# A hybrid attention and recurrent block on eight cores: unsplit float32 products at the end, roots with scale and bias, and new orders on every engine

## The chip, the cores and the metric

The kernel runs on all eight cores of one Trainium2 chip, as one launch and without any exchange between the cores. Each core computes 128 rows of the output. The cores 0 to 3 are on one die, the cores 4 to 7 on the other. The metric is the device time in microseconds (us) of the slowest core.

## The reference

One layer of a streaming encoder, on 1024 tokens of 1024 channels, all in float32:

```python
h = rms_norm(x, pre_norm_w)
z = h @ w_in + b_in              # 9 parts: q, k, v, f_logit, gate_a, x_r, gate_r, mg_a, mg_r
# attention: 16 heads of 64, logit = q.k/8 + c_t - c_s for s <= t, c = cumsum(log_sigmoid(f_logit))
y_a = (attention(q, k, v, log_f) * silu(gate_a)) @ w_branch_a
# recurrence: causal depthwise convolution of 4 taps, then two gates r, i by 16 blocks of 64x64
xc = conv(x_r); r = sigmoid(xc @ rg_wa + rg_ba); i = sigmoid(xc @ rg_wx + rg_bx)
a = exp(-8 * r * softplus(-lam)); h_t = a_t * h_(t-1) + sqrt(1 - a_t^2) * (i_t * xc_t)
y_r = (h_t * silu(gate_r)) @ w_branch_r
m = sigmoid(mg_a) * y_a + sigmoid(mg_r) * y_r
out = x + rms_norm(m @ w_out, post_norm_w)
```

## The kernel before, in words

Core c owns the tokens 128c to 128c+127. Its input is rolled so that its own tokens are always the last of eight token tiles (`OWN`); what stands before the first token is padding, which a mask row (`valid`) sets to zero and an additive row (`pad_mask`) takes out of the attention. Keys, values and the recurrence need all tokens, so every core computes them for all of them; queries, gates, merge gates and the output are for the own tile only.

**Split products.** A weight w is copied by ScalarE to `w_hi` in a reduced format (f32r, which the array multiplies in one pass), and VectorE computes `w_lo` = w - `w_hi`; activations are split in the same way. A product is then three f32r products: hi with hi, hi with lo, lo with hi. Weights come as slabs of 128x1024 (512 KB), 81 of them in front of W_out, by SyncE's queue, into a ring of six buffers (`w_lo_f`, the same memory as `w_lo`), and `w_hi` has five. Slab n is loaded when slab n-6 has been used (`s_used`), copied by `slab_hi` (L520) on ScalarE and subtracted by `slab_lo` (L1078) on VectorE. W_out (eight slabs) is loaded by `load_w_out` (L297), 1 MB at a time, into the memory of the activations' low part, which is free by then.

**Stages.** (1) Eight token tiles: `x_squares` (ScalarE, sum of squares), `x_mean` (VectorE, /1024 and + epsilon), `x_root` (ScalarE), `x_rstd` and `x_normed` (VectorE, the latter also multiplies by the pre-norm weight `pre_b`, which TensorE spreads over the partitions in `spread_pre_w`, L1930, and `copy_pre_w` brings to SBUF), `turn_x` (TensorE, eight transposes), `h_high` and `h_low`; behind each tile the first quarter of the values (`values_first`). (2) For each of eight channel tiles: x_r and k (`tile_part`), convolution, gates, decay, scan, two heads of scores, softmax and product with the values; between them, as filling, the `chunk` products for the own tile and the other quarters of the values. (3) Tail: `branch` (L1945) multiplies the gated states by eight slabs of `wr` into the banks `ps_a` and the gated heads by eight slabs of `wa` into `ps_b`; `merge_r` and `merge_a` weigh and add them to m; `turn_m` transposes m, `m_high` and `m_low` split it, `w_out` (L1971) multiplies it by W_out, and the post-norm and the residual follow.

**Orders.** Each engine has its own list of calls, written out by hand, and each call waits on semaphores for what it reads or overwrites. Nothing is planned at run time: an engine that waits in one call delays all the calls behind it. Lists: SyncE (L315 and on), GpSimd (L486), ScalarE (L739), VectorE (L1342), TensorE (L1982). GpSimd issues the small loads: the recurrence's gate weights (`gate_weights`, one buffer), the mask, the rows of c that stand beside the keys (`key_rows`), and it multiplies i by x (`ix_product`). `keys_other_half` (ScalarE's queue) copies half of the keys to the other 64 partitions by DMA; `scores` waits for it.

The products of the last slab of each branch, in the kernel before:

```python
if kt == CT - 1:
    pe.wait_ge(s_ulo, 3 if name == "wr" else 4)
whi, wlo = slab(FIRST[name, kt])
for p, (z, w) in enumerate(((u_hi, whi), (u_hi, wlo), (u, whi))):
    for b in range(2):
        last = mm(dst[:, cols], z[:, kt, :], w[:, cols], ...)
```

## Time and profile before

| | us |
|---|---|
| median of 3 runs | 497.71 |
| lowest and highest run | 493.58 and 510.48 |
| the profiled execution, slowest core | 497.96 |
| span of its slowest core (core 1), from the first to the last instruction | 496.2 |
| spans of the other seven cores | 487.7 to 492.7 |

The page of the profile tells one core of one execution. Part 1 gives each engine's busy time and share of the span (PE is TensorE's products, PEld its weight loads, DVE VectorE, ACT ScalarE, POOL GpSimd, SP SyncE; a q behind the name is the engine's queue of instructions or DMA issues). Part 2 cuts the span into 40 slices, with the busy tenths of each engine in every slice. Part 5 lists groups of instructions: line, engine, operation, what is written and read, count, busy us in all, mean ns of one, then the engine's idle time before them and what ended it. In a timeline row the bracket holds the idle time of the engine before the instruction and what released it; a bracket is missing where the engine was not idle. The granted clock is a share of 2.4 GHz.

### The profile page before, as it was taken

The numbers are of one execution on the slowest core, as the hardware profiler recorded it, in microseconds if no ns is written. First come the engines' busy times: TensorE is split into PE (matmuls) and PEld (weight loads), VectorE is DVE, ScalarE is ACT, GpSimd is POOL, SyncE is SP. The second block draws the span as 40 slices with busy tenths as digits, with TensorE's granted clock in tenths as the row PEclk, the third lists the DMA queues.
The fourth block names the chain that finished last, engine by engine and source line by source line (L and its number), as shares of the span: only waits on it lengthen the run. The fifth ranks groups of instructions, "written<-read, shape, count | busy, mean of one in ns | idle before, by whom it ended". The sixth has DMA issues, their size and how long they took to land.

```text
span 496.2 us, 6448 instructions; the slowest of 8 cores (487.7 to 496.2 us)
## 1 busy us (share of the span) xinstructions
PE 458.2 (92%) x2460; PEld 387.6 (78%) x2460; DVE 349.0 (70%) x448; ACT 320.0 (64%) x391; POOL 46.1 (9%) x57
## 2 busy tenths in 40 slices
PE   3499999899999999999999999999999999988685
PEld 0499887678877899888887998887889988767454
DVE  2688867747976855785794637787893379799693
ACT  2784637774878568557861585589463936987561
POOL 3000030102002010200210020000300200100000
PEclk9999999979999999999989999999999999998959
DMA  7922317841490111314821302168111121779901
GB/s 214 279 100 87 127 44 217 271 123 44 120 291 20 43 51 22 106 46 132 227 70 47 85 7 89 42 162 261 53 40 26 28 87 44 223 225 292 337 28 42
DMA packets 17469, 58.88 MB, mean 119 GB/s; under 512 B 2749, under 2 KB 2749, under 8 KB 17438
## 3 DMA queue, kind: packets, MB, share of 16 engines
q1 hardware_dynamic: 14482, 51.98, 33.5%
q10 hardware_dynamic: 1436, 4.28, 3.5%
q0 software_dynamic: 1520, 2.21, 1.7%
q8 instruction: 20, 0.33, 0.3%
q14 instruction: 11, 0.09, 0.1%
HBM read 53.87 MB, written 0.72 MB: 110 GB/s over the span
## 4 chain that ended last, share of the span: by engine, by line
PE 74%; DMA 13%; DVE 4%; ACT 4%; issue 3%; POOL 1%; DVEq 0%; ACTq 0%; POOLq 0%
PE ps_a L1760 16%; PE ps_b L1760 14%; DMA w_lo_f<-in_slabs 7%; PE ps_x L1837 5%; PE ps_x L1839 5%; PE ps_x L1838 5%; PE ps_s L1917 3%; DMA k_hi<-k_hi 3%; PE ps_a L1979 3%; PE ps_x L1882 3%; DMA gw_raw<-in_gate_w 2%; PE ps_a L1898 2%; PE ps_s L1866 2%; PE ps_a L1785 1%; PE ps_a L1783 1%
## 5 line engine op out<-in xcount | busy, mean ns | idle before, releaser
L1081 DVE TENSOR_TENSOR w_lo<-w_lo_f,w_hi 128x1024 fp32r<-128x1024 f32 (+2 forms) x81 | 98.4, 1221 | 12.3 <-ACT w_hi L525 12.1
L525 ACT ACTIVATE w_hi<-w_lo_f 128x1024 fp32r<-128x1024 f32 (+2 forms) x81 | 83.4, 1044 | 23.2 <-DMA w_lo_f<-in_slabs 18.1
L1837 PE MATMUL ps_x<-w_hi,h_hi 128*128 128x256 f32 x192 | 54.6, 284 | 0.0
L1838 PE MATMUL ps_x<-w_lo,h_hi 128*128 128x256 f32 x192 | 54.3, 283 | 0.0
L1839 PE MATMUL ps_x<-w_hi,h_lo 128*128 128x256 f32 x192 | 54.3, 283 | 0.0
L1760 PE MATMUL ps_a<-h_hi,w_hi 128*128 128x512 f32 x128 | 42.3, 413 | 0.0
L1760 PE MATMUL ps_b<-h_hi,w_hi 128*128 128x512 f32 x128 | 40.6, 399 | 0.0
L1760 PE MATMUL ps_a<-h_lo,w_hi 128*128 128x512 f32 x128 | 40.5, 398 | 0.0
L1760 PE MATMUL ps_a<-h_hi,w_lo 128*128 128x512 f32 x128 | 40.4, 398 | 0.0
L1760 PE MATMUL ps_b<-h_lo,w_hi 128*128 128x512 f32 x128 | 39.8, 392 | 0.0
L1760 PE MATMUL ps_b<-h_hi,w_lo 128*128 128x512 f32 x128 | 39.7, 391 | 0.0
L1837 PEld LDWEIGHTS ps_x<-w_hi,h_hi 128*128 128x128 f32 x192 | 36.8, 192 | 0.7 <-DVE p_t L1265 0.4
L1838 PEld LDWEIGHTS ps_x<-w_lo,h_hi 128*128 128x128 f32 x192 | 36.8, 192 | 0.4
L1839 PEld LDWEIGHTS ps_x<-w_hi,h_lo 128*128 128x128 f32 x192 | 36.8, 192 | 0.0
L484 POOL TENSOR_TENSOR i_t<-i_t,xc 128x1024 f32<-128x1024 f32 x8 | 19.5, 2437 | 175.7 <-ACT i_t L703 175.6
L730 ACT ACTIVATE p_t<-ps_x 128x512 fp32r<-128x512 f32 x32 | 18.7, 595 | 26.0 <-PE ps_x L1882 21.0
L1207 DVE SCALAR_TENSOR_TENSOR xc<-xpad,prm,xc 128x1024 f32<-128x1024 f32 x24 | 31.7, 1319 | 3.8 <-ACT xc L685 3.5
L1253 DVE TENSOR_REDUCE mx<-ps_s 128x1 f32<-128x1024 f32 x16 | 19.5, 1221 | 20.9 <-PE ps_s L1868 20.8
L1265 DVE TENSOR_TENSOR p_t<-ps_x,p_t 128x512 fp32r<-128x512 f32 x32 | 21.7, 684 | 10.7 <-ACT p_t L730 10.6
L1760 PEld LDWEIGHTS ps_a<-h_lo,w_hi 128*128 128x128 f32 x128 | 24.8, 193 | 5.4
L1760 PEld LDWEIGHTS ps_a<-h_hi,w_lo 128*128 128x128 f32 x128 | 24.7, 193 | 5.4
L1760 PEld LDWEIGHTS ps_b<-h_hi,w_lo 128*128 128x128 f32 x128 | 24.2, 189 | 5.2
(256 smaller groups left out, 1036.0 us busy)
## 6 DMA issues: line engine op xcount, KB each, us to landing
w_lo_f<-in_slabs SPq DMA_DIRECT2D x78, 512.0 KB, 5.2
k_hi<-k_hi ACTq DMA_DIRECT2D x16, 256.0 KB, 5.8
h_lo_f<-in_slabs SPq DMA_DIRECT2D x4, 1024.0 KB, 11.8
xc<-in_x SPq DMA_DIRECT2D x2, 512.0 KB, 6.8
p_t_f<-in_x SPq DMA_DIRECT2D x2, 512.0 KB, 20.2
merge<-in_b_merge POOLq DMA_DIRECT2D x2, 512.0 KB, 4.7
w_lo_f<-in_slabs SPq DMA_DIRECT2D x2, 408.0 KB, 7.6
xpad<-in_x SPq DMA_DIRECT2D x1, 512.0 KB, 3.4
```

The source lines that it names most:

```text
L484: nc.gpsimd.tensor_tensor(i_t[:, :], i_t[:, :], xc[:, :], ALU.mult).then_inc(s_ix, 1)
L525: nc.scalar.activation(w_hi[:, m % RING_HI, 0:width(m)], w_lo_f[:, m % RING_LO, 0:width(m)], ACT.Copy).then_inc(s_whi, 1)
L730: nc.scalar.activation(p_t[:, 4 * g:4 * g + 4, 0, :], four(turned_bank(g)), ACT.Copy).then_inc(s_phi, 1)
L1081: nc.vector.tensor_tensor(w_lo[:, m % RING_LO, 0:width(m)], w_lo_f[:, m % RING_LO, 0:width(m)], w_hi[:, m % RING_HI, 0:width(m)].bitcast(f ...
L1207: nc.vector.scalar_tensor_tensor(xc[:, :], xpad[:, j:j + SEQ], par(f"tap{j}", i), xc[:, :], ALU.mult, ALU.add).then_inc(s_conv, 1)
L1253: nc.vector.tensor_reduce(mx[:, u:u + 1], ps_s[:, :], AX.X, ALU.max).then_inc(s_max, 1)
L1265: nc.vector.tensor_tensor(p_t[:, 4 * g:4 * g + 4, 1, :], four(turned_bank(g)), p_t[:, 4 * g:4 * g + 4, 0, :].bitcast(f32), ALU.subtract).t ...
L1760: last = mm(dst[:, b * BANK:(b + 1) * BANK], w[:, cols], h[:, kt, b * BANK:(b + 1) * BANK], start=(kt == 0 and p == 0), stop=(kt == KT - 1 ...
L1837: mm(dst, h_hi[:, kt, tok], whi[:, cols], start=(kt == 0), stop=False)
L1838: mm(dst, h_hi[:, kt, tok], wlo[:, cols], start=False, stop=False)
L1839: last = mm(dst, h_lo[:, kt, tok], whi[:, cols], start=False, stop=(kt == KT - 1))
L1882: last = nc.tensor.transpose(turned_bank(g)[:, t * P:(t + 1) * P], probs[:, b * P:(b + 1) * P], ident[:, :])
```

## The change

W_out's halves are exchanged in place: `load_w_out(g)` brings slab pair (2g + 4) mod 8, so the places 0 to 3 hold W_out's slabs 4 to 7, which are split, and the places 4 to 7 its slabs 0 to 3, which are not. The last slab of `wr` and of `wa` and the first half of W_out are multiplied as they came, float32 by float32, one product for three; `last_u_high`, `last_u_low`, four `w_out_lo`, two `w_out_hi`, one m_high and one m_low fall away. `merge_r` goes by bank. The roots of the pre-norm take their scale (1/1024) and bias (epsilon) in ScalarE's instruction; `x_mean` falls away, and the two steps of `out_variance` become one that doesn't wait for the second bank's squares. `zero_pad` waits for the first transposes. All five lists have new orders.

```diff
+                def branch_raw(name, b):
+                    n = FIRST[name, KT - 1]
+                    dst, u = (ps_a, gate_r_f) if name == "wr" else (ps_b, gate_a_f)
+                    if b == 0:
+                        pe.wait_ge(s_ur if name == "wr" else s_ua, CT)
+                        pe.wait_ge(w_in_sem[n % RING_LO], 16 * (n // RING_LO + 1))
+                    cols = slice(b * BANK, (b + 1) * BANK)
+                    mm(dst[:, cols], u[:, CT - 1, :], w_lo_f[:, n % RING_LO, cols], start=False, stop=True).then_inc(s_last, 1)
...
+                def w_out_raw(b, kt):
+                    cols = slice(b * BANK, (b + 1) * BANK)
+                    if kt == 0:
+                        pe.wait_ge(s_yam, b + 1)
+                        pe.wait_ge(s_mhi, 1)
+                    pe.wait_ge(s_wo_in[2 + kt // 2], 16)
+                    mm(ps_a[:, cols], m_raw[:, kt, :], wo_raw[:, W_OUT_SPLIT + kt, cols], start=(kt == 0), stop=False)
...
-                    act.wait_ge(s_var, k + 1)
-                    nc.scalar.activation(st8[:, 2, k:k + 1], st8[:, 1, k:k + 1], ACT.Sqrt).then_inc(s_std, 1)
+                    act.wait_ge(s_eps, 1)
+                    act.wait_ge(s_ss, k + 1)
+                    nc.scalar.activation(st8[:, 2, k:k + 1], st8[:, 0, k:k + 1], ACT.Sqrt, scale=1.0 / D, bias=eps).then_inc(s_std, 1)
```

SyncE's list, the start and the tail:

```diff
-                load_pre_w()
                 load_x(0)
                 load_x(1)
+                load_pre_w()
                 load("v", 0, 0)
                 load("v", 0, 1)
+                load("v", 0, 2)
                 load_x(2)
...
                 load("wa", 1)
-                load_x_own()
                 load("wa", 2)
                 load("wa", 3)
                 load("wa", 4)
-                load_w_out(0)
                 load("wa", 5)
                 load("wa", 6)
                 load("wr", 7)
+                load_w_out(0)
+                load("wa", 7)
                 load_w_out(2)
-                load("wa", 7)
-                load_post_w()
                 load_w_out(3)
                 load_w_out(1)
+                load_x_own()
+                load_post_w()
```

GpSimd's list: `small_loads` stands ahead of `constants`; `load_merge_bias` moves from the start to behind `gate_weights(4)`; `key_rows(1)`, `key_rows(4)` and `key_rows(6)` now stand behind `ix_product(0)`, `ix_product(4)` and `ix_product(5)`.

ScalarE's list begins in this way, before and after:

```python
# before
x_squares(0); x_squares(1); gate_w_hi(0); slab_hi("v", 0, 0); x_root(0); x_root(1); slab_hi("v", 0, 1)
x_squares(2); copy_pre_w(); h_high(0); slab_hi("v", 0, 2)
# after
first_root(); x_squares(0); x_root(0); x_squares(1); x_root(1); copy_pre_w(); slab_hi("v", 0, 0)
h_high(0); slab_hi("v", 0, 1); gate_w_hi(0); slab_hi("v", 0, 2); h_high(1); x_squares(2)
```

TensorE's list, around the first scores, around the scores of head 8, and the end:

```diff
                 spread_pre_w()
                 turn_x(0)
+                turn_x(1)
                 values_first(0, 0, False, 0)
...
-                chunk("ga", 0, 0, 5)
+                chunk("ga", 0, 0, 2)
                 turn_chunk("gr", 0)
-                chunk("ga", 0, 5, 8)
+                chunk("ga", 0, 2, 8)
+                tile_part("xr", 1, 0, 3)
+                turn_chunk("ga", 0)
+                tile_part("xr", 1, 3, 4)
                 scores(0)
-                turn_chunk("ga", 0)
-                tile_part("xr", 1, 0, 5)
...
+                gates(4, 0)
                 values(2, 1, 0, 1)
...
+                gates(4, 1)
                 values(2, 1, 1, 0)
                 values(2, 1, 1, 1)
-                gates(4, 0)
                 values(2, 2, 0, 0)
-                gates(4, 1)
                 values(2, 2, 0, 1)
-                scores(8)
                 values(2, 2, 1, 0)
                 values(2, 2, 1, 1)
+                scores(8)
...
-                branch("wr", 7)
-                branch("wa", 7)
+                branch_raw("wr", 0)
+                branch_raw("wa", 0)
+                branch_raw("wr", 1)
                 turn_m(0)
+                branch_raw("wa", 1)
+                w_out_raw(0, 0)
+                w_out_raw(0, 1)
                 turn_m(1)
+                w_out_raw(1, 0)
...
```

Five more `w_out_raw` follow there, then `w_out(b, kt)` for kt from 4 to 7, both banks in turn. VectorE's list in the tail: `w_out_lo(0)` and `last_u_low("r")`, which stood ahead of `heads_gated(7)`, are gone from there; behind it come `merge_r(0)`, `merge_a(0)`, `merge_r(1)`, `merge_a(1)`, `m_low()` and the four `w_out_lo`, where `slab_lo("wr", 7)`, `slab_lo("wa", 7)` and `last_u_low("a")` stood ahead of the merges.

## Rows read from the trace of the kernel before

**Rows 1.** The page: its head, parts 1, 2 and 5 (columns as told above)

```profile
span 496.2 us, 6448 instructions; the slowest of 8 cores (487.7 to 496.2 us)
...
PE 458.2 (92%) x2460; PEld 387.6 (78%) x2460; DVE 349.0 (70%) x448; ACT 320.0 (64%) x391; POOL 46.1 (9%) x57
...
PE   3499999899999999999999999999999999988685
...
L484 POOL TENSOR_TENSOR i_t<-i_t,xc 128x1024 f32<-128x1024 f32 x8 | 19.5, 2437 | 175.7 <-ACT i_t L703 175.6
```

**Rows 2.** Spans and mean granted clock: two cores, one die

```profile
core 1: 496.2 us, clock 0.973
...
core 4: 487.7 us, clock 0.994
...
die 1 (median of its cores): 490.0 us, clock 0.991
```

**Rows 3.** Timeline of core 1, the start: start us, length us, engine, instruction [idle, releaser]

```profile
2.31 3.75 PE L1935 MATMUL ps_s<-merge,half 1*128 1x512 f32 x4 [2.31 <-DMA merge<-in_pre_w]
...
6.82 1.06 ACT L643 ACTIVATE k_hi<-xc 128x1024 fp32r<-128x1024 f32 x1 [1.15 <-DMA xc<-in_x]
...
13.42 0.42 ACT L695 ACTIVATE gw_hi<-gw_raw 128x256 fp32r<-128x256 f32 x1 [5.45 <-DMA gw_raw<-in_gate_w]
...
14.63 1.28 ACT L647 ACT_TABLE_LOAD   x1
...
16.36 1.28 DVE L1141 SCALAR_TENSOR_TENSOR xpad<-xpad,st,ps_s 128x1024 f32<-128x1024 f32 x1
...
17.78 1.94 PE L1927 MATMUL ps_a<-ident,xpad 128*128 128x128 f32 x8 [11.72 <-DVE xpad L1141]
...
17.94 1.00 ACT L571 ACTIVATE merge<-ps_s 128x1024 f32<-128x1024 f32 x1
...
20.84 0.59 PE L1815 MATMUL ps_x<-w_hi,h_hi 128*128 128x272 f32 x1 [1.11 <-ACT h_hi L652]
```

**Rows 4.** Timeline of core 1 around the first scores

```profile
92.10 0.53 ACTq L668 DMA_DIRECT2D k_hi<-k_hi  x1
...
100.12 0.79 PE L1866 MATMUL ps_s<-k_hi,q_st 128*128 128x512 f32 x1 [2.75 <-DMA k_hi<-k_hi]
```

**Rows 5.** Windows of core 1: length, busy us (instructions) by engine, clock, DMA share, GB/s

```profile
100.00:105.00 5.00, 4.88 (x14) 3.78 (x15) 1.78 (x2) 2.40 (x3) 0.00 (x0) 0.50 0.81 259
...
450.00:460.00 10.00, 8.91 (x40) 6.92 (x39) 9.49 (x11) 6.83 (x8) 0.00 (x0) 0.95 0.91 278
...
470.00:480.00 10.00, 7.39 (x21) 5.08 (x22) 8.30 (x11) 7.48 (x9) 0.00 (x0) 0.58 0.21 84
```

**Rows 6.** Timeline of core 1, the tail

```profile
461.50 1.21 DVE L1296 TENSOR_TENSOR h_lo<-h_lo_f,h_hi 128x1024 fp32r<-128x1024 f32 x1
...
464.81 0.28 DVE L1282 TENSOR_TENSOR gate_a_f<-half,gate_a_f 128x128 f32<-128x128 f32 x1
...
468.07 1.06 ACT L525 ACTIVATE w_hi<-w_lo_f 128x1024 fp32r<-128x1024 f32 x1 [4.41 <-DMA w_lo_f<-in_slabs]
...
470.64 0.74 PE L1961 MATMUL ps_b<-w_hi,v_st 128*128 128x512 f32 x2 [2.58 <-DVE gate_a L1292]
...
472.88 0.69 DVE L1307 TENSOR_TENSOR merge<-ps_b,merge 128x512 f32<-128x512 f32 x1 [0.27 <-PE ps_b L1961]
...
474.44 1.09 PE L1968 MATMUL ps_x<-ident,merge 128*128 128x128 f32 x4 [1.60 <-DVE merge L1310]
...
490.00 0.39 PE L1979 MATMUL ps_a<-h_hi,p_t 128*128 128x512 f32 x1
```

**Rows 7.** Timeline of core 4, the tail

```profile
460.11 0.28 DVE L1282 TENSOR_TENSOR gate_a_f<-half,gate_a_f 128x128 f32<-128x128 f32 x1
...
481.62 0.39 PE L1979 MATMUL ps_a<-h_hi,p_t 128*128 128x512 f32 x1
```

**Rows 8.** The chain of waits of core 1: start us, length us, what

```profile
64.72 10.88 PE ps_b L1760 x48
```

More of the change, by code:

```diff
@@ L1960, in branch @@
                             cols = slice(b * BANK, (b + 1) * BANK)
-                            last = mm(dst[:, cols], z[:, kt, :], w[:, cols], start=(kt == 0 and p == 0), stop=(kt == KT - 1 and p == 2))
+                            last = mm(dst[:, cols], z[:, kt, :], w[:, cols], start=(kt == 0 and p == 0), stop=False)
                     last.then_inc(s_used, 1)
@@ L2098, in _ @@
                 values(1, 0, 0, 1)
+                pv(3, 0)
                 values(1, 0, 1, 0)
-                pv(3, 0)
                 values(1, 0, 1, 1)
+                values(1, 1, 0, 0)
+                pv(3, 1)
+                values(1, 1, 0, 1)
                 gates(2, 0)
-                values(1, 1, 0, 0)
-                values(1, 1, 0, 1)
-                pv(3, 1)
-                gates(2, 1)
                 values(1, 1, 1, 0)
                 values(1, 1, 1, 1)
+                gates(2, 1)
                 values(1, 2, 0, 0)
+                scores(4)
                 values(1, 2, 0, 1)
```

1024 lines of the change are left out of this document (496 added, 528 removed).

## The prediction

> **What bounds the kernel now.** I read the page first, then the spans of the cores, then timelines where the page shows TensorE less than full. The page: TensorE is busy for 92% of the span, and the tenths show where it is not: the first two slices, one dip near slice 8 and the last five [rows 1]. From 106 to 430 us it has next to no idle time, so in that middle nothing is to be won that doesn't take products away, and this change takes none away there. The cores: core 1 is the slowest at 496.2 us with a mean granted clock of 0.973; the median of die 1 is 490.0, and core 4 needs 487.7 at 0.994 [rows 2]. The metric is that of the slowest core, so some 6 us of it are one core's own, most of them its lower clock, on top of what all cores share. The profiled execution took 497.96 us, 1.8 more than its longest span; the median of the runs shown is 497.71, so the sum below can be set against either.
>
> Three places hold idle time that all cores share.
>
> The start [rows 3]: the second token tile is in at 6.8, yet the first root comes after 14.6. In ScalarE's list the copy of the gate weights stands ahead of it, and sits idle for 5.45 us until 13.42 for its DMA; then a slab and a table load of 1.28 follow, then the root, the scaling at 16.36, the transposes at 17.78, and the first product of the values at 20.84.
>
> The first scores [rows 4]: the copy of half the keys is issued at 92.10 and lands at 100.1; TensorE stands for 2.75 us. For the next 5 us the granted clock is 0.50, that is 1.2 in place of 2.4 GHz, and in them twice the time is paid for each product [rows 5].
>
> The tail: in 450 to 460 VectorE is busy for 9.49 of 10 us while TensorE is not full [rows 5]: it splits a slab in 1.2 us. Then [rows 6] the last slab of wa lands only at 468.07, is copied (1.06), split, and its products start at 470.64. The merges (0.69 each) and the transposes follow, and W_out's last product starts at 490.00. The granted clock is 0.58 in 470 to 480 [rows 5]. On core 4 the same stretch, from the last gating of the heads to the last product, from start to start takes 481.6 - 460.1 = 21.5 us, on core 1 490.0 - 464.8 = 25.2 [rows 6, 7]. I put the difference down to the clock.
>
> **The change part by part.** Start. The root follows the squares at once and the gate weights' copy is behind the tiles. What limits next is `spread_pre_w`: the 4 KB row of the weight is now issued behind two tiles. Before, it was in at 2.31 and the product with it took 3.75 us [rows 3]. If it lands with the second tile at 6.8, it is spread at 10.6. Then: first scaling 1.28 to 11.9; `copy_pre_w` 1.00 to 12.9; second scaling 1.28 to 14.2; transposes of the second tile, which now stand ahead of the values, up to 1.94 to 16.2. Slabs, `h_high` and their low halves run beside these. The first values start at 16.3 in place of 20.84: -4.5. The other bound is a row that overtakes the tiles: spread by about 6.8, the same three steps from 6.8 end at 12.3: -8.5. I take the first, because the row is in the same queue as the tiles and that queue was full: before, it stood first and was in at once.
> By the Trainium skill, page "DMA: Bandwidth & Descriptors", section "Queues, rings and completion order", each DMA engine takes descriptors of a queue in ring order; by that the row waits behind the tiles, which gives the first value, and no run here shows it yet.
> `x_mean` (eight tiny ones) was hidden by VectorE's other work and brings nothing of its own. `small_loads` ahead of the constants delays the identity by some 1 us, needed at 12: nothing. The merge bias loads (1 MB) leave the start for the middle, behind two pairs of gate weights and the key rows on GpSimd, some 30 us ahead of their use: nothing. ScalarE's first call now issues the parameters' DMA and loads the root's table while it would wait for the first tile anyway. `zero_pad`'s new wait, for transposes that are over long before, holds nothing back.
>
> First scores. They now stand behind four eighths of x_r, each of six products of 0.227 us (48 in 10.88 [rows 8]), 5.4 us. The copy's wait of 2.75 is covered. Its slab, though, is split no earlier, and I leave about 0.9 of a wait there. The five cold microseconds go too and give back 2.5. Core 1: -2.75 + 0.9 - 2.5 = -4.4; a core that stayed at full clock: about -2.
>
> Tail. VectorE's work ahead of the last gating loses `w_out_lo(0)`, 1.21 [rows 6], and the small low half of the last tile, about the 0.28 of the gating, and nothing is added: the gating, which ended at 465.1, ends at 463.6. The 1.5 MB that stood ahead of the last slabs in the DMA queue are moved behind, and the slabs need no copy and no split. An unsplit product of 512 columns: two took 3.75 us in the start [rows 3], 1.88 each. At 1.2 GHz that is four passes of 512 columns (1.71) and the fill; at 2.4 GHz four passes are 0.91 by 10.88/48. Bounds 0.91 and 1.88; I take 0.85 to 0.91, as the waits that I find ahead of them (up to 1.3) are under the 2.58 that half clock followed. Against three split ones (0.68) that is dearer: ten products (twelve, of which the two of wr hide in the wait for the gating) cost 2 us more on TensorE. The chain: gating done 463.6, raw product of wa 464.5, two merges of 0.69 to 466.0, transposes (half of 1.09) 466.6, raw wa of the other bank 467.5, two raw of W_out 469.2 (m's copy and the second bank's merges lie beside them), transposes 469.8, six raw 474.9, 24 split products 5.4 to 480.3. Split halves of W_out are ready in time: four of 1.2 from 471. W_out's last slabs must land by 471. Before, all loads together ended by about 472 (a DMA share of 0.21 in 470 to 480 [rows 5]); now 1 MB of them, the residual's tile and the post-norm's weight, come behind W_out, so it is tight but enough, and those two are needed only at 480. The last product ended at 490.4: -10.1 on core 1, of which 1.5 come ahead of the gating. On core 4 the chain from the start of the gating to the end of the last product was 21.9 and would be 16.7 + 0.3: -4.9 - 1.5 = -6.4.
> The end: `out_variance`'s two small steps leave the path, -0.3.
>
> The middle's new orders. No products go, so they can't win more than the few waits of about 1 us. They can lose: `key_rows(4)` now stands behind `ix_product(4)` on GpSimd (2.44 us [rows 1]), which waits for a sigmoid behind `gates(4, 1)`; behind it wait `scores(8)`, with six value parts between, 6 x 1.36 = 8.2 us. Product 2.4 and a landing as long as the worst that the trace has for such a copy, 8.0 [rows 4], would give a wait of over 2; with a quick landing none. `queries_one(5)` is tight ahead of `scores(10)` in the same way. I put +2 for the middle, between 0 and +6.
>
> **Sum.** Core 1: 497.96 - 4.5 - 4.4 - 10.1 - 0.3 + 2 = 480.7, if it keeps full clock everywhere. A median core: 490.0 - 4.5 - 2 - 6.4 - 0.3 + 2 = 478.8. The slowest of eight is now 6.2 above die 1's median; with two of the three places gone after which its clock fell I leave 5: 483.8, with the 1.8 outside the span 485.6. I predict **485.5 us**.
>
> **The rivals.**
> 1. The forecast, 485.5: chance 0.52.
> 2. The waits move and the array stays cold in the tail. Raw products at 1.88 add ten times 1 us to the chain, or the middle's +6 comes with a cold stretch behind it. For: on core 1 half clock followed both idle times of over 2.5 us [rows 4 to 6], and the new chain has TensorE waiting three times, by up to 1.3, around the first raw products. Against: each of these is shorter than those two. 485.5 + 4 to + 8: about 491. Chance 0.32.
> 3. The row of the pre-norm's weight lands early, and the start gives 4 more: 481.5. Chance 0.10.
> 4. Slower than before: key rows behind products on GpSimd. A wait of `scores` for them costs its length and the cold stretch behind it; by rows 4 and 5 that is 2.75 + 2.5 = 5.3 for each place. Heads 2, 8 and 12 are the three places where the order changed so; with a wait at each, 15.9 us are lost where I have +2, and the sum is 485.5 + 13.9 = 499.4, over the 497.96 of before. It decides from the third wait on; below that the change stays ahead. Past 2% slower it gets only with two more such waits, at the heads where GpSimd is late in turn: 510. Against it: 8.2 us of products stand in between. Chance 0.06.
>
> The range takes in 3 on its low side and most of 2, with the middle's +6 and a fully cold W_out on the high side: **477 to 494**. A measurement of this kernel can tell about 2% from no change: faster than 487.8 is faster. 0.47 of 1's 0.52, 3 and 0.05 of 2 give 0.62; the rest of 1 and 2 and half of 4 lie within 2%, 0.35; slower 0.03.
>
> **What the profile of the changed kernel would show.** First product of the values near 16.3 on TensorE, a table load no longer between squares and root; if `spread_pre_w` starts near 2 to 3, step one was too small. The first scores with less than 1 us of idle time and a granted clock of 1.00 behind them. No DMA wait ahead of the raw products; two instructions for each of them, 0.43 us each; m's first transposes some 3 us behind the gating, W_out's last product 17 behind it. Wrong would be the forecast if scores of heads 8, 10 or 12 wait for a DMA or for GpSimd, if the window of the raw products shows a granted clock near 0.5, or if W_out's last pair lands after 471.

## The result, and the profile after

The changed kernel takes 475.2 us (median of four, the lowest 473.0) where the kernel before took 496.9 in the same session: a ratio of 0.957, 95% interval 0.949 to 0.965, and in a second measurement 0.958 (0.955 to 0.961). That is 21 us faster. The forecast was 485.5, the range began at 477.0: the direction was right, the gain (21 us for 12) nearly twice what I had summed to. (Ratios and their intervals leave out executions in which one die ran slower as a whole; where a median below lies far above its ratio, it holds such executions.)

The page of the profiled execution, its slowest core being core 3:

```profile
span 471.2 us, 6391 instructions; the slowest of 8 cores (465.5 to 471.2 us)
...
PE 448.3 (95%) x2448; PEld 377.1 (80%) x2448; DVE 336.1 (71%) x432; ACT 300.1 (64%) x374; POOL 46.4 (10%) x57
...
PE   3899998999999999999999999999999999988985
...
PEclk9999999999999999999999999999999999999998
```

The start's second tenth has gone from 4 to 8, the 8 of slice 8 has gone and one stands in slice 7, and one of the tail's low tenths, the 6, has become a 9 [rows 1]. The spans by core:

```profile
core 3: 471.2 us, clock 0.997
...
die 0 (median of its cores): 469.0 us, clock 0.997
die 1 (median of its cores): 468.0 us, clock 0.997
```

No core's granted clock fell while it had products in this execution; the slowest is 2 to 3 above the medians, where it was 6 [rows 2]. The start, on core 3 (start us, length us, engine, instruction, idle time before and what ended it):

```profile
7.82 3.75 PE L1907 MATMUL ps_s<-merge,half 1*128 1x512 f32 x4 [7.82 <-DMA merge<-in_pre_w]
...
11.69 1.28 DVE L1134 SCALAR_TENSOR_TENSOR xpad<-xpad,st,ps_s 128x1024 f32<-128x1024 f32 x1 [2.83 <-PE ps_s L1907]
13.06 1.03 ACT L575 ACTIVATE merge<-ps_s 128x1024 f32<-128x1024 f32 x1 [2.38 <-DVE xpad L1134]
...
13.11 1.94 PE L1899 MATMUL ps_a<-ident,xpad 128*128 128x128 f32 x8 [1.54 <-DVE xpad L1134]
14.19 1.28 DVE L1134 SCALAR_TENSOR_TENSOR xc<-xc,st,merge 128x1024 f32<-128x1024 f32 x1 [1.15 <-ACT merge L575]
...
15.53 1.97 PE L1899 MATMUL ps_b<-ident,xc 128*128 128x128 f32 x8 [0.48 <-DVE xc L1134]
```

The row of the pre-norm's weight is the releaser, as step one had it: in at 7.8 (6.2 to 7.8 on the eight cores), spread at 11.6, and the first product of the values starts at 17.1 here and between 15.3 and 16.8 on the other cores (before: 20.5 to 21.4). On seven of the eight cores the row landed between the first tile and the second, 0.4 to 1.4 us ahead of the second. The tail, same core:

```profile
448.81 1.02 PE L1925 MATMUL ps_a<-w_lo_f,gate_r_f 128*128 128x512 f32 x2
...
450.57 0.63 PE L1947 MATMUL ps_x<-ident,merge 128*128 128x128 f32 x4 [0.74 <-DVE merge L1300]
451.03 1.02 PE L1925 MATMUL ps_b<-w_lo_f,gate_a_f 128*128 128x512 f32 x2
...
452.52 1.95 PE L1956 MATMUL ps_a<-h_lo_f,p_t_f 128*128 128x512 f32 x4 [0.47 <-DMA h_lo_f<-in_slabs]
...
454.75 5.32 PE L1956 MATMUL ps_a<-h_lo_f,p_t_f 128*128 128x512 f32 x12
...
457.51 1.91 ACT L612 ACTIVATE h_hi<-h_lo_f 128x2048 fp32r<-128x2048 f32 x1 [1.96 <-DMA h_lo_f<-in_slabs]
...
459.50 0.80 PE L1963 MATMUL ps_a<-h_hi,p_t 128*128 128x512 f32 x1
...
465.15 0.39 PE L1963 MATMUL ps_a<-h_hi,p_t 128*128 128x512 f32 x1
```

An unsplit product of 512 columns is two instructions. Their starts lie 0.43 us apart, twelve take 5.32 us, so a product costs 0.87, within the forecast's 0.85 to 0.91. From the last gating (447.5) to the start of the last product there are 17.7 us here; before, 21.5 on core 4 and 25.2 on core 1 [rows 6, 7].

**One measure for all runs.** To see where the 21 us came from I take TensorE's lateness: the time t, less the full-speed cost of all products that started before t. That cost is the distance between two starts at full speed in these traces: 0.227 us for 512 columns [rows 8], 0.125 for 272, 0.120 for 256, 0.109 for a transpose of 128, 0.43 for each instruction of an unsplit product. It doesn't depend on the order of the products. Worked out from the timelines, median of the eight cores, with the mean times of three milestones of the tail:

| lateness at, us | 20 | 50 | 115 | 250 | 300 | 400 | first product of the branches | last gating | last product |
|---|---|---|---|---|---|---|---|---|---|
| before | 17.4 | 20.4 | 26.4 | 30.0 | 33.2 | 35.8 | 433.0 | 462.5 | 484.8 |
| changed | 13.5 | 13.6 | 15.8 | 17.5 | 17.9 | 18.8 | 415.4 | 444.9 | 462.3 |
| changed, second measurement | 13.8 | 14.0 | 15.8 | 18.2 | 18.6 | 20.2 | 416.0 | 445.9 | 464.0 |
| before + start | 13.6 | 13.8 | 19.3 | 23.2 | 25.1 | 27.2 | 424.9 | 454.6 | 477.1 |
| before + first scores | 17.4 | 21.1 | 24.2 | 26.5 | 28.5 | 30.4 | 428.0 | 457.7 | 480.3 |
| before + middle | 17.4 | 20.5 | 26.4 | 30.1 | 30.4 | 32.7 | 429.4 | 462.2 | 484.8 |
| before + tail | 17.4 | 21.0 | 27.3 | 32.5 | 34.8 | 36.5 | 433.6 | 464.1 | 481.6 |
| before + middle + tail | 17.4 | 20.2 | 26.8 | 31.3 | 31.5 | 33.7 | 431.0 | 460.7 | 478.6 |
| changed, start undone | 17.4 | 20.7 | 23.3 | 25.7 | 26.1 | 27.5 | 423.3 | 452.6 | 470.8 |
| changed, first scores undone | 13.4 | 13.6 | 19.0 | 22.6 | 23.0 | 23.8 | 420.4 | 449.7 | 467.3 |
| changed, middle undone | 13.8 | 14.0 | 16.3 | 18.9 | 20.8 | 22.9 | 420.6 | 450.5 | 468.5 |
| changed, tail undone | 13.5 | 13.5 | 15.4 | 17.3 | 17.5 | 19.5 | 416.1 | 448.5 | 471.0 |

Each row is one execution, and the two of the changed kernel differ by 1.4 us at 400. Between before and changed, the start (to 50 us) won 6.8, the first scores (50 to 115) 3.8, the middle (115 to 400) 6.4, and what follows 5.5. Next to the terms of the sum for a median core (4.5, 2, a cost of 2, 6.4), the first three are too small by 2.3, 1.8 and 8.4, the last too large by 0.9. Part of the middle's 6.4 is not the change's: near 247 to 263 us the cores of die 0 were granted 0.81 in this execution of the kernel before (rows below). From 115 to 400 us the lateness of a core of die 1 rose by 7.4 on the mean before and by 3.2 after, which leaves 4.2 for the middle. Two small tables of core 4, which is on die 1, show waits of the middle (what TensorE waited for from 115 to 400 us: us in total, times, longest). The kernel before:

```profile
PE ps_x L1882 <- DVE probs L1261: 1.8, 2, 0.9
PE ps_s L1866 <- ACT i_t L703: 1.1, 1, 1.1
PE ps_s L1917 <- ACT xpad L699: 0.8, 1, 0.8
```

The changed kernel:

```profile
PE ps_s L1838 <- ACT i_t L705: 0.6, 1, 0.6
PE ps_a L1732 <- DVE w_lo L1077: 0.3, 1, 0.3
```

In all, TensorE was idle there for 1.7 to 5.1 us on a core before and for 0.0 to 1.0 after. These rows told me the places; the experiments test them.

### The profile page after: what moved, and what is told of

Read it like the earlier page. It is cut to its first block, busy times and chain, and to the rows that moved or that the text cites. A ratio compares the mean times of both kernels' runs of the same rounds, so it can differ in the third digit from the quotient of the medians.

```text
span 471.2 us, 6391 instructions; the slowest of 8 cores (465.5 to 471.2 us)
## 1 busy us (share of the span) xinstructions
PE 448.3 (95%) x2448; PEld 377.1 (80%) x2448; DVE 336.1 (71%) x432; ACT 300.1 (64%) x374; POOL 46.4 (10%) x57
## 4 chain that ended last, share of the span: by engine, by line
PE 86%; DMA 9%; DVE 2%; issue 1%; ACT 1%; DVEq 0%; SPq 0%; ACTq 0%
PE ps_a L1732 19%; PE ps_b L1732 19%; PE ps_x L1809 5%; DMA w_lo_f<-in_slabs 5%; PE ps_x L1810 5%; PE ps_x L1811 5%; PE ps_s L1889 4%; PE ps_x L1854 3%; DMA h_lo_f<-in_slabs 3%; PE ps_a L1870 2%; PE ps_a L1940 2%; PE ps_s L1838 2%; PE ps_s L1839 2%; PE ps_a L1956 2%; PE ps_a L1755 1%
## 5 line engine op out<-in xcount | busy, mean ns | idle before, releaser
L1077 DVE TENSOR_TENSOR w_lo<-w_lo_f,w_hi 128x1024 fp32r<-128x1024 f32 (+2 forms) x79 | 94.5, 1210 | 14.8 <-ACT w_hi L529 14.6
L529 ACT ACTIVATE w_hi<-w_lo_f 128x1024 fp32r<-128x1024 f32 (+2 forms) x79 | 81.1, 1043 | 25.2 <-DMA w_lo_f<-in_slabs 15.0
L1732 PE MATMUL ps_a<-h_hi,w_hi 128*128 128x512 f32 x128 | 40.7, 399 | 0.8 <-DVE w_lo L1077 0.8
L732 ACT ACTIVATE p_t<-ps_x 128x512 fp32r<-128x512 f32 x32 | 18.8, 592 | 21.7 <-PE ps_x L1854 19.6
L725 ACT ACTIVATE probs<-ps_s,ngm 128x1024 f32<-128x1024 f32 x16 | 17.8, 1114 | 22.0 <-DVE ngm L1249 20.1
L1201 DVE SCALAR_TENSOR_TENSOR xc<-xpad,prm,xc 128x1024 f32<-128x1024 f32 x24 | 30.7, 1278 | 1.6 <-ACT xc L687 1.4
L1247 DVE TENSOR_REDUCE mx<-ps_s 128x1 f32<-128x1024 f32 x16 | 19.5, 1221 | 16.8 <-PE ps_s L1840 16.8
## 6 DMA issues: line engine op xcount, KB each, us to landing
h_lo_f<-in_slabs SPq DMA_DIRECT2D x4, 1024.0 KB, 13.6
xc<-in_x SPq DMA_DIRECT2D x2, 512.0 KB, 12.6
```

Source lines behind the costliest of these rows:

```text
L529: nc.scalar.activation(w_hi[:, m % RING_HI, 0:width(m)], w_lo_f[:, m % RING_LO, 0:width(m)], ACT.Copy).then_inc(s_whi, 1)
L725: nc.scalar.activation(probs[:, :], ps_s[:, :], ACT.Exp, scale=SCALE, bias=ngm[:, u:u + 1], accum_out=rs[:, u:u + 1]).then_inc(s_exp, 1)
L732: nc.scalar.activation(p_t[:, 4 * g:4 * g + 4, 0, :], four(turned_bank(g)), ACT.Copy).then_inc(s_phi, 1)
L1077: nc.vector.tensor_tensor(w_lo[:, m % RING_LO, 0:width(m)], w_lo_f[:, m % RING_LO, 0:width(m)], w_hi[:, m % RING_HI, 0:width(m)].bitcast(f ...
L1201: nc.vector.scalar_tensor_tensor(xc[:, :], xpad[:, j:j + SEQ], par(f"tap{j}", i), xc[:, :], ALU.mult, ALU.add).then_inc(s_conv, 1)
L1247: nc.vector.tensor_reduce(mx[:, u:u + 1], ps_s[:, :], AX.X, ALU.max).then_inc(s_max, 1)
```

## The experiments

My reading after the two traces was: each of the four parts wins, the middle too. The main rival was the forecast's own step (the new orders of the middle cost 2). The undone part is always the lists of all engines in that stretch, with everything else as in the changed kernel.

**1. The start undone.**

```diff
+load_pre_w()            # SyncE: the row first again
 load_x(0)
 load_x(1)
-load_pre_w()
...
 x_squares(0)            # ScalarE: as before from here to slab_hi("k", 0)
 x_squares(1)
+gate_w_hi(0)
+slab_hi("v", 0, 0)
 x_root(0)
```

> The changed kernel with its start put back: on every engine the order of before up to TensorE's first product of head pair 0's keys (the gate weights' copy and split ahead of the roots, the pre-norm row first in the queue, the merge bias loads early); the roots stay scaled. Changed kernel: 475.2. The prediction's step (the start is worth 4.5): 479.7. My reading of the two traces since (the stage of the token tiles won another 2.5 us between 20 and 50 us): 482.2. Rival (TensorE's later stages wait less when the start is late, so most of it is given back): under 478.

481.9 us, ratio 0.971 (0.968 to 0.974). Beside 0.9574, the mean of the changed kernel's two ratios, the start is worth 0.0136 of 496.5, that is 6.8 us, not 4.5. Such a difference has an interval of 2 to 3 us to either side. The roots stay scaled here, and the first values come at 20.7 to 22.7, no sooner than before: the new orders win the time, not the roots. The timeline of core 4 shows the part I had not counted:

```profile
18.15 1.94 PE L1899 MATMUL ps_a<-ident,xpad 128*128 128x128 f32 x8 [12.13 <-DVE xpad L1134]
...
21.20 0.59 PE L1787 MATMUL ps_x<-w_hi,h_hi 128*128 128x272 f32 x1 [1.11 <-ACT h_hi L654]
21.60 0.43 PE L1788 MATMUL ps_x<-w_lo,h_hi 128*128 128x272 f32 x1
...
23.86 0.43 PE L1788 MATMUL ps_x<-w_lo,h_hi 128*128 128x272 f32 x1
24.09 1.91 PE L1899 MATMUL ps_b<-ident,xc 128*128 128x128 f32 x8
...
27.70 0.29 PE L1788 MATMUL ps_x<-w_lo,h_hi 128*128 128x272 f32 x1
```

The first values' products start 0.23 us apart, half speed, and 0.12 apart only from a point between 23.7 and 28.4 on the eight cores. In the changed kernel that point comes at 15.1 to 19.4, at most 2.6 us behind the first of them (before: 4 to 6 behind). The profile's clock row shows 1.00 in this stretch in all these kernels; the spacing of the products shows the half speed, the row doesn't. The trace's first record of the clock lies where the full spacing begins (24.4 us on core 1 of the kernel before, 17.5 on core 3 of the changed one); ahead of it there is no record.

**2. The first scores undone.**

> The changed kernel with the orders of before on ScalarE, VectorE, GpSimd and TensorE between the first keys (50 us) and the scores of heads 2 and 3 (about 130 us), so that the first scores stand right behind the gate chunk again. Changed kernel: 475.2. The prediction's step (worth 2 on a core at full clock, 4.4 with the half clock stretch): 477.2 to 479.6. My reading since (80 to 130 us holds small waits besides the one for the keys' copy, 4 to 6 us together): 479.2 to 481.2. Rival (the wait is real but the middle absorbs it, since the other engines run ahead): no more than 1, 476.2.

483.6 us, ratio 0.976 (0.973 to 0.979): 9 us, more than any theory had. The cores lost 4 where expected, and 2 to 5 more between 250 and 300. I had put back GpSimd's old order as far as the key rows of pair 4, next to a TensorE order that doesn't go with it. With that seam mended:

> As the run before it with the orders of before between the first keys and the scores of heads 2 and 3, but with GpSimd's list put back only up to the gate weights of pair 2; the one of before had GpSimd's order of before up to the key rows of heads 8 and 9, and lost 2 to 6 of its 8 us between 250 and 300 us, behind those rows. Changed kernel: 474.3 to 475.2. The prediction's step: 477.2 to 479.6. My reading (4 to 6 us between 80 and 130): 479 to 481. Rival (the seam on GpSimd was not the cause): 483.6 again.

479.4 us, ratio 0.966 (0.961 to 0.971): 4.2 us. That is near the forecast's upper value, 4.4, which it had kept for a core with a half clock stretch; seven of the eight cores here kept full clock.

**3. The middle undone.** Three runs, since the first two were wrong at their seams.

```diff
 gates(4, 1)             # TensorE, one of the places
-values(2, 1, 1, 0)
-values(2, 1, 1, 1)
-values(2, 2, 0, 0)
 values(2, 2, 0, 1)
-values(2, 2, 1, 0)
-values(2, 2, 1, 1)
 scores(8)
+values(2, 2, 1, 0)
+values(2, 2, 1, 1)
```

> The changed kernel with the orders of before on ScalarE, VectorE, GpSimd (from the gate weights of pair 5 on) and TensorE from the scores of heads 2 and 3 to the last split branch slab. Changed kernel: 475.2. The prediction's step (the new orders of the middle cost 2, bounds 0 to 6): 473.2, as low as 469. My reading since (they win 2 to 4, because the middle of before had many waits of a few tenths that the page's tenths do not show, and half clock stretches near 250 to 300 us on some cores): 477.2 to 479.2. Rival (they neither win nor cost): 475.2.

492 us and more, slower than any theory. The timeline of core 4 shows why:

```profile
277.40 2.34 POOL L488 TENSOR_TENSOR i_t<-i_t,xc 128x1024 f32<-128x1024 f32 x1 [24.86 <-ACT i_t L705]
...
279.69 1.07 POOL L484 DMA_DIRECT2D k_lo<-c_scratch  x2
...
282.55 0.77 PE L1838 MATMUL ps_s<-k_hi,q_st 128*128 128x512 f32 x1 [4.97 <-issue]
```

GpSimd's product waits for a sigmoid, the key rows behind it are issued at 279.7, and the scores of head 8 stand for 5.0 us; the products behind them start 0.21 apart until 286.4. That is rival 4's mechanism, made by my mixture of two lists (the changed GpSimd order with the old TensorE order), and its price is what the rival took, 5.3, and more. The changed kernel itself avoids it by moving the scores back by two more value parts.

> As the first run with the middle's order of before, but GpSimd too has its order of before from the gate weights of pair 3 on, so that the key rows of heads 8 and 9 stand ahead of pair 4's product again, as before. In the first run they stood behind it, and the scores of head 8 waited 5.0 us for them at half clock behind. Changed kernel: 474.3 to 475.2. The prediction's step (the new orders cost 2, bounds 0 to 6): 473.2, as low as 469. My reading (they win 2 to 4): 477 to 479. Second theory (the old middle's order is only tolerable with the waits of the old start in front: TensorE comes sooner now and runs into each engine's lateness, so the old order gives the start's gain back): 482 or more, with waits of 2 us and more ahead of scores and transposes of the probabilities. Rival (all of the loss was the seam on GpSimd): 475.

ratio 0.974 (0.967 to 0.982). The middle itself now cost little, and near 442 us, at the last heads, stands a wait of 5.9: again a seam:

```profile
447.86 1.19 PE L1870 MATMUL ps_s<-p_t,v_st 128*128 128x256 f32 x4 [5.87 <-DVE half L1266]
```

> The changed kernel with the middle's order of before once more, both seams mended: GpSimd has its order of before from the gate weights of pair 3 on, and TensorE goes over to the changed order right after the first slab of wa. In the run before, TensorE's old order asked for the last heads' products ahead of halves that ScalarE's changed list copies only behind the last slab, a wait of 5.9 us that neither kernel has. Changed kernel: 474.4. The prediction's step (the new orders cost 2, bounds 0 to 6): 472.4, as low as 468. My reading (they win 2 to 4): 476.5 to 478.5. Second theory (the old order gives the start's gain back): 481 or more.

481.1 us, ratio 0.966 (0.960 to 0.973): 4.3 us, with nearly 4 to either side. By the table, 2 to 3 of them are lost by 300 us and 3 to 4 by 400. In the profiled execution two cores of die 0 were granted 0.81 from 444 us on; the median span of die 1, which was not, is 472.5, and 468.0 and 469.2 in the changed kernel. The forecast's step (they cost 2) is refuted; the theory that the old order gives the start's gain back (481 or more where the changed kernel has 474.4, that is 6.6) is not needed, but lies within the interval.

**4. The tail undone.**

> The changed kernel with the tail of before: last slabs of both branches and all of W_out split, the merges, the load order at the end and the two-step variance as before. Changed kernel: 475.2. The prediction's step (6.7 on a core at full clock, 10.4 where the clock falls): 481.9, or 485.6 if a core falls. My reading since (the tail from the last gating took 18.1 where 21.5 was before, and 1.5 come ahead of it): 480.1 to 481 at full clock. Rival (the tail's gain is nearly all the clock, since unsplit products cost TensorE as much as the splits cost VectorE): the stretch from the last gating to the last product is 21 on every core with full clock in its windows, 478 or less.

ratio 0.972 (0.969 to 0.975): 7.3 us. From the last gating to the last product 22.5 us in place of 17.4 (means of eight cores), 5.1. The rest, 3 us, lies ahead of the gating: from the first product of the branches to the last gating 32.4 in place of 29.5. The same stretch takes 32.8 in the run of the middle alone (below), and 29.3 to 30.5 in the other rows of the table. Core 4 of this run shows what stands there:

```profile
440.25 2.27 DVE L1244 TENSOR_TENSOR_SCAN xpad<-xc_hi_f,xc_lo_f 128x1024 f32<-128x1024 f32 x1
442.45 1.19 DVE L1083 TENSOR_TENSOR w_lo<-w_lo_f,w_hi 128x1024 fp32r<-128x1024 f32 x1
443.79 0.70 PE L1954 MATMUL ps_b<-w_hi,v_st 128*128 128x512 f32 x2 [2.01 <-DVE w_lo L1083]
```

VectorE's old list has the scan ahead of a slab's split, and TensorE's new one asks for the slab sooner. In both runs TensorE stands 2.3 to 2.9 us for such splits in this stretch on every core, in the changed kernel 0.2. So most of these 3 us are a seam too: the last heads' order on TensorE and the tail's lists on ScalarE and VectorE go together. Without it the tail is worth 4 to 5.

A rival was that the tail's gain is the clock's: in this run every core had a half clock stretch of 3.4 to 6.8 us in the tail, in the changed kernel's first profile none. Cores without one between the gating and the last product take 21.3 to 21.8 in the kernel before (cores 2, 6 and 7) and 17.1 to 18.1 in the changed kernel, so some 4 us are left at full clock.

**5. The parts added alone to the kernel before.**

> The kernel before with the changed start alone: scaled roots, gate weights and mask behind the tiles, the new orders up to the first product of the first keys; all else as before. Kernel before: 495.7. The prediction's step (4.5): 491.2. My reading (7, as its undoing in the changed kernel cost 7): 488.7. Rival (later waits of the old orders take a part back): 491 to 493, with values near 16 us and the scores of heads 0 less than 5 us earlier than before.

487.3 us, ratio 0.982 (0.976 to 0.988): 9.0 us. None is taken back later: the lateness is 6.6 less than before's at 50 us, 7.1 at 115, 8.6 at 400.

> The kernel before with the changed orders between the first keys and the scores of heads 2 and 3 alone. Its undoing in the changed kernel cost 4.4. The prediction's step: 2 on a core at full clock, 4.4 with the half clock stretch: 491.3 to 493.7. My reading: 491.3, as the undoing. Rival (the later waits of the old middle take it back): 494 or more.

492.1 us, ratio 0.990 (0.985 to 0.994): 5.1 us.

> The kernel before with the changed orders of ScalarE, VectorE, GpSimd and TensorE from the scores of heads 2 and 3 to the last split branch slab; start, first scores and tail as before. Kernel before: 495.7. The prediction's step: 497.7 (bounds 495.7 to 501.7). My reading (they win 2 to 4): 492 to 494. Second theory (new orders win only where TensorE comes early, behind the new start): 495 to 497, no difference.

496.2 us, ratio 1.002 (0.999 to 1.005): nothing. Yet its lateness at 400 us is 3.1 less than before's (1.9 on die 1, which kept 1.00 from 115 to 400 us in both), and the branches start 3.6 earlier; then the 3 us of the seam at the last heads take it back. By itself this run can't tell nothing from the forecast's cost of 2.

> The kernel before with the changed tail alone, from the last heads on (unsplit last slabs and half of W_out, the merges by banks, the later loads of the residual and the post-norm's weight); start, first scores and middle as before. Kernel before: 495.7. The prediction's step: 6.7 on a core at full clock, 10.4 on the slowest: 485.3 to 489. Its undoing in the changed kernel cost 7.5. If the parts are independent: 488.2. If the old middle keeps its lateness for the tail (a wait for the last heads that the changed tail does not have): 490 to 492.

494.7 us, ratio 0.993 (0.991 to 0.996): 3.4 us. Gating to last product 17.5 in place of 22.3, as it should be; but the gating came no earlier behind the branches' start (30.5 in place of 29.5), where the forecast had it 1.5 earlier. This kernel and the next also have the scaled roots; their first values come at 20.6 to 22.0, as before.

> The kernel before with the changed middle and the changed tail together (orders from the scores of heads 2 and 3 on, unsplit products, loads of the tail); start and first scores as before. Alone, the middle gave nothing (ratio 1.002) and the tail 3.4 (0.993). If the two are independent of each other: 3 us, 492.5. If the middle's gain belongs with the changed tail (the old order of the last heads has waits in front of the tail that hide the tail's gain, and the old tail has waits that hide the middle's): the 22 us less what start and first scores cost when undone (7.0 and 4.4), so 10 to 11, 485 to 486. Prediction's steps (6.7 less 2): 491.

491.2 us, ratio 0.986 (0.981 to 0.990): 7.0 us, between the two values; the forecast's steps gave 4.7, just outside the interval. With 9.0 for the start and 5.1 for the first scores this makes 21.1, the whole. The parts are nearly independent once no list is cut where two engines' orders belong together; the intervals, 2 us to either side, leave room for one or two us of interplay.

**6. The order of the last loads.**

```diff
 load("wa", 1)
+load_x_own()
 load("wa", 2)
...
 load_w_out(2)
+load_post_w()
 load_w_out(3)
 load_w_out(1)
-load_x_own()
-load_post_w()
```

> The changed kernel with only the loads of the tail reordered: the residual's tile (512 KB) again ahead of the third slab of wa and the post-norm's weight (512 KB) ahead of W_out's last two pairs, as before. Changed kernel: 474.4. The prediction's step (this order is what lets the last slabs and W_out's last pair land in time; the queue is full from 440 to 455): 1 MB at about 300 GB/s is 3.5 us later for W_out's last pair, on which the split waits 2 us already: 477 to 478. Rival (the residual's tile goes through while the queue has room, near 425, and only the post-norm's weight delays W_out): 475.5 to 476.

478.2 and 479.6 us in its two fastest executions, where the changed kernel's best four in the same session lie from 474.9 to 477.6: 2 to 3 us, with no interval. The slowest core's span is 476.3 and 473.1. Core 3 of this kernel:

```profile
458.64 6.26 PE L1956 MATMUL ps_a<-h_lo_f,p_t_f 128*128 128x512 f32 x10 [1.90 <-DMA h_lo_f<-in_slabs]
...
461.34 1.91 ACT L612 ACTIVATE h_hi<-h_lo_f 128x2048 fp32r<-128x2048 f32 x1 [4.83 <-DMA h_lo_f<-in_slabs]
```

The same core of the changed kernel, same session:

```profile
457.75 1.91 ACT L612 ACTIVATE h_hi<-h_lo_f 128x2048 fp32r<-128x2048 f32 x1 [1.63 <-DMA h_lo_f<-in_slabs]
```

The pair lands 3.6 us later on this core (1 MB at 300 GB/s is 3.5, as worked out), 2.7 later on the mean of the eight. Core 3 also had two half clock stretches in this tail and is not typical. From the last gating to the last product the eight cores take 19.9 on the mean, where the tail of before takes 22.3 to 22.6 and the changed kernel 17.4 and 18.1 in its two profiles. So of the tail's 4 to 5 about 2 hang on the order of the loads, and the unsplit products bring some 2.5. The price of unsplit products had been right; that near half of the gain is the queue's I had not said.

**7. The row first in the queue**, the second bound of step one.

```diff
+load_pre_w()
 load_x(0)
 load_x(1)
-load_pre_w()
```

> The changed kernel with the 4 KB row of the pre-norm's weight issued ahead of the first two token tiles. Changed kernel: 474.3 to 475.2. The row then is in near 2.3, the product with it ends by 6.1, and the first scaling can follow the first root at 7.6 in place of 11.4; the next bounds are the second tile's root (10.2), its scaling, and the first slabs of the values. The prediction's second bound for the start (4 us more than the first): 470.5 to 471. My reading, more guarded: TensorE then stands from 6 to 9 us and runs its first products at half clock for longer, which takes 1 to 2 back: 472.5. Rival (the first slabs, behind the tiles in the queue, set the first product, not the row): 474.5, no difference, with the values' first product waiting for a slab.

472.6 us, ratio 0.953 (0.948 to 0.957).

> The changed kernel itself again, beside the next run on the same chip: a ratio to the kernel before near 0.957, as in its own measurement (474 to 475 us).

> The changed kernel with the pre-norm's row first in the queue, again, with five rounds. In its first run its ratio was 0.9525 and the changed kernel's, on another chip, 0.9569. By the trace the first product of the values came 2 to 4 us earlier, but on the cores whose tiles landed late (7 to 8.5 us) only 2. My reading: 2 us less than the changed kernel in this call. Rival (the slowest core is one whose tiles land late, and it gains nothing): the same within 0.3%.

Side by side: 0.9564 (0.953 to 0.960) and 0.9579 (0.955 to 0.961) for the changed kernel. No difference that can be measured. The row was in at 2.3 to 2.6, the first products came at 12.6 to 14.7, with 1.5 to 2.3 less lateness at 20 us than in the changed kernel; at 115 us it was 1.8 less in the first run and 0.4 less in the second. On the slow cores the tile, not the row, was last (core 5 of the first of these runs):

```profile
6.94 1.06 ACT L644 ACTIVATE k_hi<-xpad 128x1024 fp32r<-128x1024 f32 x1 [4.24 <-DMA xpad<-in_x]
...
10.14 1.94 PE L1899 MATMUL ps_a<-ident,xpad 128*128 128x128 f32 x8 [4.00 <-DVE xpad L1134]
```

So rival 3's 4 us are not there. Side by side nothing is left of the earlier start; the first run's 0.953 and the 0.951 of a kernel below leave room for 2 us.

**8. TensorE kept busy in the start.** Products of zeros fill its idle time, in the kernel of experiment 1 (36 of them) and of experiment 7 (7). The edit, with its helper written out:

```diff
 spread_pre_w()
+for _ in range(36):
+    mm(ps_x[:, 0:BANK], k_lo[HD:P, 0, 0:P], k_lo[HD:P, 0, 0:BANK], start=True, stop=True)
 turn_x(0)
```

> The changed kernel with the start of before, as in the first experiment (481.4), and 36 products of zeros (64 by 128 by 512, into a bank that is overwritten) on TensorE in its 12 us of idle time between the row's product and the first transposes. It tells apart what the second part of the start's gain is. If it is the half clock behind the 12 us of idle time (products of 0.43 us until 26 us where 0.28 is full speed; the prediction did not count it): the first products run at full speed, and the time is 478.5 to 479.5. Rival (it is waits for the second tile, and these stay): 481.4. Should the filling overrun the 12 us because it never speeds up, it takes 15.5 and the first transposes start near 22, not 18: 484.

487.6 us, ratio 0.981 (0.975 to 0.987), 5 us slower than without them. Core 4:

```profile
5.99 15.72 PE L1914 MATMUL ps_x<-k_lo 64*128 64x512 f32 x36
21.64 1.97 PE L1899 MATMUL ps_a<-ident,xpad 128*128 128x128 f32 x8
...
27.38 0.43 PE L1788 MATMUL ps_x<-w_lo,h_hi 128*128 128x272 f32 x1
```

All 36 ran at 0.44 us, half speed, for 15.7 us without a gap, and the values' products behind them went on at half speed until 28 to 31 us. They overran the idle time, and the clock did not rise for them. So the experiment doesn't tell what it was made for, and what the half-speed stretch costs stays worked out, not shown; it shows that this filling (zeros, on half the rows) is no use.

> The changed kernel with the pre-norm's row first in the queue (472.1) and seven such products of zeros between the row's product and the first transposes, where TensorE stood for 3 to 4 us. If the clock is what is left: transposes of 1.04 in place of 1.94 and full speed from the first product of the values, 470.5 to 471.2. Rival (the first slabs' arrival sets the pace there): 472.1, no difference.

472.6 us, ratio 0.951 (0.945 to 0.956), as row first without it. Its transposes still took 1.94 to 1.97.

## Why the prediction was wrong

- **"From 106 to 430 us it has next to no idle time, so in that middle nothing is to be won that doesn't take products away"**, and its consequence, the middle's +2: this step failed. A tenth of 9 in the page [rows 1] is anything from 90%, and there are 26 such slices of 12.4 us between 106 and 430. From 115 to 400 us TensorE's lateness rose by 7.4 on a core of die 1 before, by 3.2 after; 2.8 of these 4.2 are idle time (3.2 and 0.4), the rest products that follow each other more slowly. Undoing the orders costs 4.3; the forecast had them cost 2. It was the largest miss: 6 us by the ratios and by the lateness of die 1. I weighed only what the new orders could lose (rival 4), and took no measure of what the old ones lost in small pieces.
- **Start, −4.5:** the mechanism and its times came out as written (the row's landing 6.2 to 7.8 for 6.8, values at 15.3 to 17.1 for 16.3). Mis-sized was the term: 6.8 when undone, 9.0 when added. I had priced the idle time only. The products behind it ran at half speed for 4 to 6 us before and for 0 to 2.6 after, by my estimate worth about 2; no run isolates it. I had used this rule at the first scores and not here, because the clock row showed 1.00.
The Trainium skill, page "TensorE: Matmul & The Clock Gate", section "Seeing it yourself", warns that the recorded clock events have been observed to be unreliable. In this case the records that exist agree with the spacing of the products, to 0.1 us on the cores named above; what misled was the stretch ahead of the first one.
By the Trainium skill, page "DMA: Bandwidth & Descriptors", section "Queues, rings and completion order", each DMA engine takes descriptors in ring order, which the prediction weighed. With the row behind the tiles (6.1 to 7.8) and ahead of them (2.3 to 2.6) measured now, the trace agrees that it waits its turn.
- **First scores, −2 on a median core, −4.4 on core 1:** measured 4.2 and 5.1. The mechanism was right, the size for a core at full clock wasn't: core 4 had waited 2.7 for the keys' copy like core 1, and besides it 1.3 for a stage of ScalarE, 0.8 for probabilities and 0.3 for a sigmoid between 60 and 115 us. Of these core 1 of the changed kernel, in its second profile, has one, of 1.0, and 0.5 for a slab. My 2 left 0.9 of the wait standing and counted none of the others.
- **The tail:** from the start of the last gating to the end of the last product 17.0 forecast, 17.8 measured (17.4 to its start); unsplit products 0.85 to 0.91, measured 0.87. Two small things came out otherwise. The loads were "tight but enough": ScalarE waits 1.2 to 4.6 for W_out's last pair, which lands 9 to 12 us behind the gating and not within 7.4, and TensorE in its turn up to 1.2 for the last slab of wa, 0.5 for W_out's first products and 0.7 for a split. Failed: "1.5 come ahead of the gating". VectorE lost that work and the gating came no earlier behind the branches (29.5 in both kernels). And core 1's extra 3.7 was not this part's: its granted clock was 0.58 from 470 to 480 [rows 5], and the seven others of the kernel before take 21.3 to 22.5. So 4 to 5 in place of 6.4 and 10.1.
- **The slowest of eight, 5 above the median:** measured 2 to 3. I had put core 1's low clock down to its idle times alone. A window of core 1 of the kernel before shows that not all of it is theirs (columns as in [rows 5]):

```profile
250.00:255.00 5.00, 5.00 (x22) 4.18 (x22) 4.91 (x6) 4.96 (x6) 0.00 (x0) 0.81 0.09 33
255.00:260.00 5.00, 5.00 (x23) 3.98 (x22) 4.55 (x8) 0.74 (x2) 2.05 (x4) 0.81 0.02 5
```

TensorE was fully busy, had no wait, and was granted 0.81. The same stretch, about 247 to 263, shows 0.81 on all four cores of die 0 and 1.00 on die 1. That is 3 us of one die in one execution; as it met all four cores alike, it does not set core 1 apart from them.
The Trainium skill, page "TensorE: Matmul & The Clock Gate", section "Seeing it yourself", tells of a limiter that takes a whole die to 13/16 when three of its cores run dense products, and holds it while the load lasts; 13/16 is 0.8125. The trace agrees in height and, here, in that it is one die. It differs in two things, and the measurement decides: the clock was back at 1.00 from 265 to 270 us with TensorE still busy for 5.00 of 5 us on cores 0 and 2, and in the last run of experiment 3 only two cores of a die had it. Cores 0 and 2 of that run:

```profile
450.00:460.00 10.00, 9.22 (x25) 3.97 (x24) 5.80 (x11) 5.76 (x7) 0.00 (x0) 0.81 1.00 313
...
450.00:460.00 10.00, 9.49 (x30) 4.80 (x31) 6.61 (x9) 4.60 (x5) 0.00 (x0) 1.00 0.83 258
```

No execution of the changed kernel that was profiled shows it in the middle; whether the change has a part in that, these runs don't tell.
- **Rival 4** did not happen in the changed kernel, which placed the scores with room, but the first middle run shows its mechanism and price. **Rival 2** (a cold array in the tail) did not happen in the first profile: 1.00 in the windows up to 460 us on all cores. In the second it met one core of eight, core 3:

```profile
448.00:452.00 4.00, 3.79 (x7) 1.45 (x8) 1.70 (x3) 0.31 (x1) 0.00 (x0) 0.57 1.01 283
```

Its stretch from the gating to the last product took 20.3 us where the others took 17.1 to 18.8. So the rival was real, but rare and small: some 2.5 us where it had 4 to 8. "Idle times of over 2.5 us" does not tell when: in the kernel before, core 4 waited 2.73 at the first scores and stayed at 1.00, core 6 waited 2.36 and fell to 0.50.

What stays open: how 1 to 2 us of interplay between the parts are shared, and why the gating did not follow VectorE's smaller load.

## What to carry to other kernels

Before writing "nothing to be won here", measure the stretch with a sum, elapsed time less the products' full-speed durations at its two ends; rows of nines hid 7 us in 285. Price an idle time of TensorE with the half-speed stretch behind it everywhere, and read that stretch from the spacing of the products. Orders of several engines form sets: a list put back or moved on one engine alone cost 3 to 6 us at its seam, so cut all engines at a point where they have done the same work, and look for a new wait at the cut before reading the time.

## What the runs showed of the hardware

- 36 products in a row of zeros with 64 rows and 512 columns took 0.44 us each, half speed, for 15.7 us; products of real data on 128 rows went from 0.23 to 0.12 us apart within 3 to 6 us of the first of them in the kernel of experiment 1.
- In the start the profile's granted clock reads 1.00 while products of 272 columns start 0.23 us apart and later 0.12. The trace's first clock record lies where the full spacing begins.
- A die as a whole was granted 0.81 for 15 us with TensorE, VectorE and ScalarE busy for 5.00, 4.91 and 4.96 of 5 us on core 1. In another run two cores of a die were granted 0.81 for 31 and 35 us while the two others had 1.00.
- A 4 KB row issued behind two tiles of 512 KB in one queue landed at 6.1 to 7.8 us, issued first at 2.3 to 2.6. On seven of eight cores it landed after the first tile and before the second.
